# Group norm inside the chunks of the RWKV state scan, and the output projection in column halves

**Trace summary.** How to read it: one execution, slowest core, us unless ns; L and a number is a source line. 1 busy time by engine, 2 the same in 40 slices (tenths; PEclk the granted TensorE clock), 3 DMA queues, 4 the chain that set the end, 5 groups by cost and what they waited for, 6 DMA issues and landing times.

```text
span 1222.5 us, 22353 instructions
## 1 busy us (share of the span) xinstructions
PE 1082.8 (89%) x9697; PEld 990.6 (81%) x9697; DVE 579.1 (47%) x960; ACT 383.1 (31%) x683; POOL 195.1 (16%) x263
## 2 busy tenths in 40 slices
PE   5898899685998969899885798999999999999696
PEld 4898798574665558788773797999999999999596
DVE  2748783775567653524427626333333332221542
ACT  3433253445245532111113125222222221111531
POOL 9796602520000010400220000000000000000000
PEclk9898999897678899758797798999999999999899
DMA  7341347520070010000000121233233222233021
GB/s 208 86 104 54 103 124 242 153 60 1 1 224 19 1 51 3 2 2 2 2 24 19 52 85 54 79 94 104 74 99 104 73 92 95 96 95 104 1 70 70
DMA packets 82326, 89.44 MB, mean 73 GB/s; under 512 B 13407, under 2 KB 77093, under 8 KB 80821
## 3 DMA queue, kind: packets, MB, share of 16 engines
q1 hardware_dynamic: 74832, 65.12, 17.8%
q0 software_dynamic: 5616, 16.38, 4.2%
q10 hardware_dynamic: 1780, 6.52, 1.4%
HBM read 78.72 MB, written 11.37 MB: 74 GB/s over the span
## 4 chain that ended last, share of the span: by engine, by line
PE 69%; DVE 15%; POOL 6%; issue 4%; ACT 3%; DMA 2%; POOLq 1%; ACTq 0%; SPq 0%; DVEq 0%
PE psum L810 40%; PE psum L843 3%; PE psum L758 3%; PE psum L1210 2%; PE psum L1256 2%; PE psum L1239 2%; PE psum L1264 2%; PE psum L1086 2%; PE psum L1125 1%; POOL arena L579 1%; DMA ring<-in_w_in 1%; PE psum L1078 1%; PE psum L789 1%; POOL XR L582 1%; PE psum L1304 1%
## 5 line engine op out<-in xcount | busy, mean ns | idle before, releaser
L810 PE MATMUL psum<-x_hi,w_hi 128*128 128x260 f32 x960 | 274.9, 286 | 12.0 <-DVE x_lo L1932 6.2
L810 PE MATMUL psum<-x_lo,w_hi 128*128 128x260 f32 x960 | 274.2, 286 | 0.0
L810 PE MATMUL psum<-x_hi,w_lo 128*128 128x260 f32 x960 | 273.1, 285 | 0.0
L810 PEld LDWEIGHTS psum<-x_hi,w_hi 128*128 128x128 f32 x960 | 182.9, 190 | 13.2 <-DVE x_lo L1932 6.6
L810 PEld LDWEIGHTS psum<-x_lo,w_hi 128*128 128x128 f32 x960 | 183.2, 191 | 0.1
L810 PEld LDWEIGHTS psum<-x_hi,w_lo 128*128 128x128 f32 x960 | 183.2, 191 | 0.0
L1925 DVE TENSOR_TENSOR w_lo<-ring,w_hi 128x2048 fp32r<-128x2048 f32 (+1 forms) x42 | 94.1, 2241 | 186.2 <-ACT w_hi L1451 186.2
L1451 ACT ACTIVATE w_hi<-ring 128x2048 fp32r<-128x2048 f32 (+1 forms) x42 | 78.4, 1868 | 119.4 <-PE psum L810 119.4
L758 PE MATMUL psum<-ident,arena 128*128 128x128 f32 (+3 forms) x368 | 65.3, 320 | 45.6 <-DMA arena<-in_x_sample 9.2
L758 PEld LDWEIGHTS psum<-ident,arena 128*128 128x128 f32 (+3 forms) x368 | 47.4, 162 | 69.1 <-issue 13.2
L810 PE MATMUL psum<-act_hi,w_hi 128*128 128x260 f32 x352 | 99.6, 283 | 0.0
(11 more groups left out here) (403 smaller groups left out, 2045.7 us busy)
## 6 DMA issues: line engine op xcount, KB each, us to landing
ring<-in_w_gate SPq DMA_DIRECT2D x11, 1024.0 KB, 5.4
ring<-in_w_up SPq DMA_DIRECT2D x11, 1024.0 KB, 5.3
ring<-in_w_down SPq DMA_DIRECT2D x8, 1024.0 KB, 5.0
ring<-in_w_in SPq DMA_DIRECT2D x14, 512.0 KB, 5.3
rwkv_factors<-arena ACTq DMA_DIRECT2D x4, 1024.0 KB, 8.8
ring<-in_cmp_w SPq DMA_DIRECT2D x4, 1024.0 KB, 6.6
arena<-rwkv_factors SPq DMA_DIRECT2D x4, 1024.0 KB, 8.0
ring<-in_w_ple_gate SPq DMA_DIRECT2D x4, 1024.0 KB, 4.9
```

What stands on the lines that cost most here:

```text
L810: mm(pss[h][:, 0:hi - lo], w[:, k, j * P:(j + 1) * P], x[:, k0 + k, lo:hi], start=(start and k == 0 and i == 0), stop=(stop and last))\
```

**Timings so far.**

- median of three runs: 1237.83 us (1222.79 to 1237.92)
- the profiled execution, its own time: 1224.42 us
- its span, first to last instruction: 1222.5 us
- mean granted TensorE clock: 0.903
- busy: TensorE, DVE, ACT, POOL: 1082.8, 579.1, 383.1, 195.1 us

**Computes.**

```python
y = scan(...)                                   # 8 heads x 64, per token
mu = mean(y, over the 64 of a head); var = mean((y - mu) ** 2)
y = (y - mu) * rsqrt(var + GN_EPS) * ln_w + ln_b          # group norm
y = (y + bonus) * (sigmoid(gd) @ g2)                      # gate
x = x + concat(o_nsa, y) @ w_out                          # output projection, 1024 x 1024
x = x + (silu(rmsnorm(x) @ w_gate) * (rmsnorm(x) @ w_up)) @ w_down
```

**Modification.** The change does this:

1. The group norm goes by chunk of tokens (128 columns x four feature tiles, 512 columns together), and its steps for chunk c - 1 stand between the levels of chunk c. The mean is taken off by the matmul itself, with a matrix `centre` = identity - blk/64, and ACT squares and copies the result. The bias ln_b is added to the bonus rows beforehand. The decode tokens' norm and chunk 2's stand in chunk 3; chunk 3's own comes after the loop.
2. The output projection starts with the left column half (260 columns) of the first four output tiles. Input tiles 0 to 3 (attention) of that half have their own high part `o_hi0`, made in chunk 1.
3. DVE's sums for the decode state stand inside the levels of chunks 0 to 2 (after levels 32 of chunks 0 and 1, and after levels 4 of chunks 1 and 2), no longer at the chunks' ends.
4. The splitting of `wo` chunks 0 and 1 moves into chunk 3.

Cut to its core (pe, act, dve programs in this order; indentation reduced):

```diff
+def gn_means(c):
+    eng.wait_ge(*at(f"ye{c}"))
+    ps = open_(f"gm{c}")
+    mm(gn_bank(ps, c), centre, gn_y(c), start=True, stop=True)\
+        .then_inc(pe.done, pe.tick(f"gm{c}"))
+def gn_squares(c):
+    eng.wait_ge(*at(f"gsq{c}"))
+    ps = open_(f"gv{c}")
+    mm(gn_bank(ps, c), blk[:, :], gn_sq(c), start=True, stop=True)\
+        .then_inc(pe.done, pe.tick(f"gv{c}"))
+def gn_gates(c):
+    lo, n = GN_COLS[c]
+    ps = open_(f"gg{c}")
+    eng.wait_ge(*at("g2w"))
+    for f in range(4):
+        mm(ps[:, f * n:(f + 1) * n], g2w[:, f * P:(f + 1) * P], XR[:, 13, 1 + lo:1 + lo + n], start=True, stop=True)\
+            .then_inc(pe.done, pe.tick(*([f"gg{c}"] if f == 3 else ())))
+def decode_y():
+    eng.wait_ge(*at("ydt"))
+    ps = open_("yd")
+    for f in range(4):
+        turn_(ps[:, f * NB:(f + 1) * NB], ydt[:, f * P:(f + 1) * P], NB)\
+            .then_inc(pe.done, pe.tick(*(["yd"] if f == 3 else ())))
+def wo_first(m):
+    if m % 2 == 0:
+        eng.wait_ge(*at(("lo", ("wo", m // 2))))
+    wo_banks[m] = {0: open_(f"wo{m}h0", 2 + m)}
+    dense(f"wo{m}", ("wo", m // 2), m % 2, o_hi0, x_lo, 4, 0, stop=False, pss=wo_banks[m], wait=None if m else "olo", halves=(0,))
+wo_banks = {}
...
+        if c and n == 2:
+            gn_means(c - 1)
+        elif c and n == 8:
+            gn_squares(c - 1)
+        elif c and n == 32:
+            gn_gates(c - 1)
+        if last and n == 4:
+            decode_y()
+        elif last and n == 8:
+            gn_means(QT)
+        elif last and n == 16:
+            gn_squares(QT)
+        elif last and n == 32:
+            gn_gates(QT)
...
+    else:
+        wo_first(0)
...
+for m in range(1, 4):
+    wo_first(m)
+eng.wait_ge(*at("ye3"))
+ps = open_("gm3", 1)
+mm(gn_bank(ps, 3), centre, gn_y(3), start=True, stop=True)\
+    .then_inc(pe.done, pe.tick("gm3"))
 eng.wait_ge(*at("Hend"))
-eng.wait_ge(*at("ydt"))
+dense("wo0", ("wo", 0), 0, x_hi, x_lo, 4, 4, start=False, pss=wo_banks[0], wait="olo", halves=(0,), w0=4)
+eng.wait_ge(*at("gsq3"))
+ps = open_("gv3", 7)
+mm(gn_bank(ps, 3), blk[:, :], gn_sq(3), start=True, stop=True)\
+    .then_inc(pe.done, pe.tick("gv3"))
+for m in range(1, 4):
+    dense(f"wo{m}", ("wo", m // 2), m % 2, x_hi, x_lo, 4, 4, start=False, pss=wo_banks[m], halves=(0,), w0=4)
+ps = open_("gg3", 6)
...
-banks(range(8))
-eng.wait_ge(*at("g2w"))
-eng.wait_ge(*at("yall"))
-for f in range(5):
-    if f < 4:
-        for h, (lo, hi) in enumerate(HALFS):
-            ps = open_(f"gm{f}h{h}")
-            mm(ps[:, 0:hi - lo], blk[:, :], oT[:, 4 + f, lo:hi], start=True, stop=True)\
-                .then_inc(pe.done, pe.tick(f"gm{f}h{h}"))
-    if f:
-        eng.wait_ge(*at(f"gsq{f - 1}"))
-        for h, (lo, hi) in enumerate(HALFS):
...
+    mm(ps[:, f * P:(f + 1) * P], g2w[:, f * P:(f + 1) * P], XR[:, 13, 1 + 3 * P:1 + T], start=True, stop=True)\
+        .then_inc(pe.done, pe.tick(*(["gg3"] if f == 3 else ())))
...
-for c in range(4):
+for m, b in zip(range(4), (0, 1, 7, 2)):
+    wo_banks[m] = {1: open_(f"wo{m}h1", b)}
+    dense(f"wo{m}", ("wo", m // 2), m % 2, x_hi, x_lo, 4, 0, stop=False, pss=wo_banks[m], wait=None if m else "olo", halves=(1,))
+for m in range(4):
+    dense(f"wo{m}", ("wo", m // 2), m % 2, x_hi, x_lo, 4, 4, start=False, pss=wo_banks[m], wait=None if m else "olo", used=(m % 2 == 1), halves=(1,), w0=4)
+banks((6, 3, 4, 5, 0, 1, 7, 2))
+for c in (2, 3):
     eng.wait_ge(*at(("lo", ("wo", c))))
     for j in range(2):
-        dense(f"wo{2 * c + j}", ("wo", c), j, x_hi, x_lo, used=(j == 1), wait=None if c or j else "olo")
+        g = f"wo{2 * c + j}"
+        pss = {0: open_(f"{g}h0"), 1: open_(f"{g}h1")}
+        dense(g, ("wo", c), j, o_hi0, x_lo, 4, 0, stop=False, pss=pss, halves=(0,))
+        dense(g, ("wo", c), j, x_hi, x_lo, 4, 4, start=False, pss=pss, halves=(0,), w0=4)
+        dense(g, ("wo", c), j, x_hi, x_lo, pss=pss, used=(j == 1), halves=(1,))
...
+def gn_centre(c):
+    eng.wait_ge(*at(f"gm{c}"))
+    eng.activation(gn_sq(c), gn_bank(bank(f"gm{c}"), c), ACT.Square)\
+        .then_inc(ac.done, ac.tick(f"gsq{c}"))
+    eng.activation(gn_y(c), gn_bank(bank(f"gm{c}"), c), ACT.Copy)\
+        .then_inc(ac.done, ac.tick(("free", f"gm{c}")))
+def gn_root(c):
+    eng.wait_ge(*at(f"gv{c}"))
+    if c >= 2:
+        eng.wait_ge(*at({2: "gn0", 3: "gn4", 4: "gn1"}[c]))
+    eng.activation(gn_rs(c), gn_bank(bank(f"gv{c}"), c), ACT.Sqrt, scale=1.0 / HD, bias=eps[:, 1:2])\
+        .then_inc(ac.done, ac.tick(f"grt{c}", ("free", f"gv{c}")))
+def o_hi(k0, h, into=x_hi):
+    lo, hi = HALFS[h]
+    eng.activation(into[:, k0:k0 + 4, lo:hi], oT[:, k0:k0 + 4, lo:hi], ACT.Copy)\
+        .then_inc(ac.done, ac.tick(f"ohi{k0}h{h}"))
...
+        if c and n == 2:
+            gn_centre(c - 1)
+        elif c and n == 8:
+            gn_root(c - 1)
+        if c == 1 and n == 16:
+            o_hi(0, 0, o_hi0)
+        if c == QT - 1:
+            if n == 4:
+                eng.wait_ge(*at("yd"))
+                eng.activation(gn_y(QT), gn_bank(bank("yd"), QT), ACT.Copy)\
+                    .then_inc(ac.done, ac.tick(("free", "yd"), f"ye{QT}"))
+            elif n == 8:
+                gn_centre(QT)
+            elif n == 16:
+                gn_root(QT)
+                eng.wait_ge(*at("y2p"))
+                hi_of_chunk(("wo", 0))
+            elif n == 32:
+                hi_of_chunk(("wo", 1))
...
-eng.wait_ge(*at("wkt"))
+eng.wait_ge(*at("wk"))
 eng.wait_ge(*at("yd_sum1"))
-hi_of_chunk(("wo", 0))
-hi_of_input("o", lambda k: "wkt", tiles=range(4))
-for f in range(4):
-    if f >= 2:
...
-    if f == 0:
-        hi_of_chunk(("wo", 1))
-    if f >= 2:
-        hi_of_input("o", lambda k: f"yf{k - 4}", tiles=[4 + f - 2])
+eng.wait_ge(*at("yf2"))
+o_hi(4, 0)
+gn_centre(3)
+o_hi(0, 1)
+gn_root(3)
+eng.wait_ge(*at("yf3"))
+o_hi(4, 1)
 ac.end("rwkv")
 ac.stage("ffn")
-hi_of_input("o", lambda k: f"yf{k - 4}", tiles=[6, 7])
...
-    cp(XR[:, 8 + f, 1:1 + NT], XR[:, 4 + f, 1:1 + NT])\
+    ts(XR[:, 8 + f, 1:1 + NT], XR[:, 4 + f, 1:1 + NT], col("ln_b", f), None, ALU.add)\
+stt(out=centre, in0=blk[:, :], scalar=-1.0 / HD, in1=ident[:, :], op0=ALU.mult, op1=ALU.add)\
+    .then_inc(v_.done, v_.tick())
...
+def state_sum(kind, h):
+    eng.wait_ge(*at(f"{kind}_in{h}"))
+    eng.tensor_reduce((sa if kind == "sa" else yd)[:, h * 16:(h + 1) * 16], S2, AX.X, ALU.add)\
+        .then_inc(v_.done, v_.tick(f"{kind}_sum{h}"))
+def gn_scale(c, fs):
+    rs, y = gn_rs(c), gn_y(c)
+    eng.wait_ge(*at(f"grt{c}"))
+    for f in fs:
+        eng.reciprocal(rs[:, f, :], rs[:, f, :])\
+            .then_inc(v_.done, v_.tick())
+    eng.wait_ge(*v_.latest())
+    for f in fs:
+        stt(out=y[:, f, :], in0=y[:, f, :], scalar=col("ln_w", f), in1=rs[:, f, :], op0=ALU.mult, op1=ALU.mult)\
+            .then_inc(v_.done, v_.tick(f"gn{c}"))
+def gn_gate(c):
+    lo, n = GN_COLS[c]
+    eng.wait_ge(*at(f"gn{c}"))
+    tt(gn_y(c), gn_y(c), XR[:, 8:12, 1 + lo:1 + lo + n], ALU.add)\
+        .then_inc(v_.done, v_.tick())
+    eng.wait_ge(*v_.latest())
+    eng.wait_ge(*at(f"gg{c}"))
+    tt(gn_y(c), gn_bank(bank(f"gg{c}"), c), gn_y(c), ALU.mult)\
+        .then_inc(v_.done, v_.tick(("free", f"gg{c}"), f"yf{c}"))
+def o_lo(k0, h, high=x_hi):
+    lo, hi = HALFS[h]
+    eng.wait_ge(*at(f"ohi{k0}h{h}"))
+    tt(x_lo[:, k0:k0 + 4, lo:hi], oT[:, k0:k0 + 4, lo:hi], high[:, k0:k0 + 4, lo:hi].bitcast(F32), ALU.subtract)\
+        .then_inc(v_.done, v_.tick(*(f"olo{k}h{h}" for k in range(k0, k0 + 4))))
...
+        if c and n in (16, 32):
+            gn_scale(c - 1, (0, 1) if n == 16 else (2, 3))
+        if (c, n) in ((0, 32), (1, 32)):
+            state_sum("sa", c)
+        elif (c, n) in ((1, 4), (2, 4)):
+            state_sum("yd", c - 1)
+        if c == 1 and n == 32:
+            o_lo(0, 0, o_hi0)
+        if c == QT - 1 and n == 32:
+            gn_scale(QT, range(4))
+    if c == QT - 1:
+        lo_of_chunk(("wo", 0))
...
+    if c:
+        gn_gate(c - 1)
+    if c == QT - 1:
+        gn_gate(QT)
...
+    else:
+        lo_of_chunk(("wo", 1))
...
-    (kind, into), h = (("sa", sa), ("yd", yd))[c % 2], c // 2
-    eng.wait_ge(*v_.latest())
-    eng.wait_ge(*at(f"{kind}_in{h}"))
-    eng.tensor_reduce(into[:, h * 16:(h + 1) * 16], S2, AX.X, ALU.add)\
-        .then_inc(v_.done, v_.tick(f"{kind}_sum{h}"))
...
-centred(0)
-lo_of_chunk(("wo", 0))
-lo_of_input("o", tiles=range(4))
-centred(1)
-gated(0)
-centred(2)
-gated(1)
-centred(3)
-lo_of_input("o", tiles=[4])
-gated(2)
-lo_of_input("o", tiles=[5])
-gated(3)
-lo_of_input("o", tiles=[6, 7])
+o_lo(4, 0)
+o_lo(0, 1)
+gn_scale(3, (0, 1))
+gn_scale(3, (2, 3))
+gn_gate(3)
+o_lo(4, 1)
 v_.end("rwkv")
 v_.stage("ffn")
-lo_of_chunk(("wo", 1))
...
+for m in range(4):
+    wo_out(m, 0)
+for m in range(4):
+    wo_out(m, 1)
+    if m in (1, 3):
+        lo_of_chunk(("wo", m // 2 + 2))
+for m in range(4, KD):
+    for h in range(2):
+        wo_out(m, h)
+    if m == 5:
+        lo_of_chunk(("wg", 0))
```

99 lines of the change are left out of this document (33 added, 66 removed).

**Forecast.** TensorE bounds the chunks and projection, with DVE busiest in the group norm between. From 1224.4 us: tail -41.9 and +1.0, chunk starts -8.1, added chunk work +11.0, preparation +0.9, sum -37.1, giving 1187 us, range 1178 to 1196.

**After the run.** The changed kernel takes **1180.53 us** (median of 4 runs, 1178.88 to 1184.69), against 1230.5 us for the kernel before in the same session (4 runs, 1222.79 to 1237.92): ratio 0.96, 95% interval 0.9513 to 0.9686. The forecast was 1187, with a range of 1178 to 1196.

A forecast was written before the change was run, and what follows sets the result against it.

The forecast's parts named there:

- sign of being wrong: Granted clock in the chunks far from before's values, or DVE, not TensorE, busy throughout the first 20 us after y3.
- Step 1: Tail after chunk 3's y: 93.1 us falls to 51.2, gain 41.9, less 1.0 for half clock after a pause.
- The three waits: TensorE in the tail: 2.5 us before wo0's second half, 0.5 in the right halves, 1.2 before wo chunk 2.
- Rival C: A second wait in the tail, DVE's list or ACT late and the right halves standing still: +12, 1199 us; chance 13%.
- Step 2: Starts of chunks 1 to 3: gain 8.1 us with the sums gone, 2 of it clock in chunk 3.
- POOL's burst: Six passes, 13.5 us, meet the adds preparing chunk 1, gain there only 1.0; chunk 1's own burst falls in gaps.
- Step 3: Work the chunks take on: +3.4 in chunk 1, +1.7 in chunk 2, +5.9 in chunk 3, sum 11.0 us.
- before W: hidden: The gates on DVE (1.75 us) stand in a gap of 3.73 and cost nothing, up to 1.8 if W came early.
- the stall in chunk 3: TensorE waits before T of level 64 because DVE is late: 3.0 us (1 to 4.5).
- Rival A: The clock gains: chunk 1 runs like chunk 0, 20 us less, 1167 us; chance 22%.
- Step 4: Preparation ahead of the first product: four copies become adds, one instruction joins; +0.9 us (0.3 to 2.5).
- Rival B: The other kind of run, 15 us longer for reasons outside the change: median at 1202 us; chance 15%.

The follow-up runs named there:

- e6_wk_early: The changed kernel with the first products of wo2 and wo3 issued after gm3 and wk instead of before them; 1179.34 us.
- e1_sums: The kernel before with only the decode state sums moved, after levels 32 of chunks 0 and 1 and levels 4 of chunks 1 and 2; 1192.26 us.
- e7_gm_twice: The changed kernel with the group norm's mean product gm of chunks 0 to 2, and the decode one, computed twice; 1187.59 us.
- e3_fill: The kernel before with five extra fp32 matmuls of 512 columns ahead of the first T of chunks 1 to 3; 1214.61 us.
- e5_gg_late: The changed kernel with gate products gg of chunks 0 and 1 issued behind the products of unit 7 instead of before them; 1176.95 us.
- e2_sums_at_ends: The changed kernel with sa sums back at the ends of chunks 0 and 1, yd sums after levels 32 of chunks 1 and 2; 1195.3 us.
- e11_fill_w: e8_all with two extra fp32 matmuls of 512 columns just before W in chunks 0 and 3; 1157.69 us.
- e9_sums_early: e1_sums with the four state sums at the earlier places of e8_all; 1194.78 us.
- e8_all: The changed kernel with five moves: gg late, gm3 and wk early, wo chunk 0's split later, o_lo(0,0) later, state sums earlier; 1162.74 us.
- e12_gg_sums: The changed kernel with two of the moves of e8_all, gg late and the state sums early; 1165.92 us.
- e10_gg_back: e8_all with gg of chunks 0 and 1 back before the products of unit 7; 1169.95 us.

**Why the prediction was right, and where it was not.**

The tail and the chunks' starts came out as forecast, and the range held the time; the forecast was 6.5 us too high. The clock did not come out. The prediction named as a sign of being wrong a granted clock in the chunks far from 0.96, 0.54, 0.79 and 0.89; it was 0.84, 0.81, 0.84 and 0.91, and the 0.81 is far from 0.54. By its own steps, on the profiled runs:

| step | forecast | measured |
|---|---|---|
| 1. tail | -40.9 | -38.8 |
| 2. starts of chunks 1 to 3 | -8.1 | -7.8 |
| 3. what the chunks take on | +11.0 | +16.5 |
| clock inside the loop | in steps 2 and 3: -2.0 and +1.7 | -15.2 |
| 4. preparation | +0.9 | +4.3 |
| behind the norm | 0 | +1.6 |

That the sum fits so well is in good part luck. The forecast missed 15.2 us of clock that came back, and set the other terms 12.9 us too low (2.1, 0.3, 5.5, 3.4 and 1.6 by the rows); the two misses nearly cancel.

**Step 1** held. The three waits were foreseen to about 0.3 us each. The tail was 54.0 us and not 52.2 (51.2 + 1.0): the fp32 products gm3, gv3 and gg3 take 1.0 to 1.1 us each in place of 0.57 (some 1.4), and the clock behind the pause cost 1.6 in place of 1.0. In e6_wk_early both went together, the pause and the lost clock. Rival C's second wait did not come: a reciprocal of 128 columns took 0.88 us where the line through two rows gave 0.95.

**Step 2** held in its sum (8.10 to 0.33 us of idling), by luck in two terms. Its 8.1 was 6.1 of idling and 2.0 of clock in chunk 3, which did not come: chunk 3 lost 3.3 us before and 3.3 after. Of the idling I gave chunk 1 only 1.0 because of POOL's burst. The collision did not happen in the profiled run, where chunk 0 ran from W at 0.57, 15.9 us in place of 10.1, and so came to those adds after the burst. In e1_sums and e7_gm_twice chunk 0 had 1.00 there and the collision came, 4.64 us for two adds that take 1.39. The Trainium skill, "SBUF — State Buffer", section "Who interferes with whom", says that the second of the two engines is blocked until the first one's instruction ends. The 4.64 us agree: each of the two adds takes 2.32, as long as one pass of 2.35.

**Step 3** failed in a size and in a wait. Its 16.5 is worked out: the loop's net grew by 8.7 us, and 7.8 of idling went out of it. The size: I took four records as four matmuls and 0.57 us for 512 columns. It is two records to an fp32 matmul, 1.0 to 1.1 us for the first and 0.86 for one more (e7_gm_twice), so 3.1 us per chunk in place of 1.7. The filler of e3_fill shows it plainly: five matmuls are ten records and take 4.5 us. The earlier trace rows already had it: 1.15 us for a group norm product of 520 columns in two halves. The wait: the prediction put the gates into DVE's gap of 3.73 us "before W: hidden". That gap lies before DVE's copy of W, while TensorE computes W, and the gate has to be done before W starts, since W's bank was gg's: 1.88 and 1.04 us. I had priced who waits for DVE and not who waits for the bank that DVE reads. e5_gg_late shows it by taking it away. The wait of chunk 1 is the longer one for POOL's sake: the prediction had that burst meet `o_lo(0,0)` and the gate's add in "gaps", but the add took 1.32 us beside it, against 0.68 in chunk 2, and W waited for it. DVE, chunk 1 and chunk 2:

```profile
533.80 1.32 DVE L2560 TENSOR_TENSOR hT<-hT,XR 128x512 f32<-128x512 f32 x1
...
580.14 0.68 DVE L2560 TENSOR_TENSOR hT<-hT,XR 128x512 f32<-128x512 f32 x1
```

Against that, the stall in chunk 3 was 1.43 and not 3.0. The products (9.3 for 6.8), the waits (2.9) and the stall (-1.6) make 3.8 of the 5.5 us that were missed; the rest is not placed.

**The clock** was the largest miss. Rival A had 20 us for chunk 1, and in the profiled run it came: the clock lost 27.3 us in the row of chunk 1 in the earlier trace rows and 8.6 in that of the changed kernel, nearly 19 less. Chunk 0, which was to stay as it was, lost 5 us more, so the loop got 15.2 back. The step of the prediction that failed is its term for the clock at the chunks' starts: 2.0 in chunk 3 alone, and chunk 1 held at half clock. That the clock hangs on what TensorE does at a chunk's start is what e3_fill shows (filled, 13.6 us less lost), and from the other side e2_sums_at_ends (sums at the ends of chunks, 14.4 us more lost). Why the low clock lasts 3 us behind one pause and 55 behind another stays open. The Trainium skill, "TensorE: Matmul & The Clock Gate", section "What's actually happening", has it that the clock is throttled by default and that activity releases it. e3_fill (levels of chunk 1 at 0.96 with the filler, 0.51 without) and e11_fill_w (1.00 again at the end of the filler) agree. The runs don't bear out that a busy engine is enough: e9_sums_early had 15.90 us busy of 15.90 at 0.57. What stands before W seems to matter, and by which property is not settled.

**Step 4**: the adds took 1.69 us in place of 1.49 for four, and TensorE's wait there grew by 0.35 (4.36 to 4.71). The rest of the 4.3 is not the change's. In nine of the other kernels the first X, behind the same instructions or those of before, came between 457.8 and 460.3 us, against 463.4 in the profiled run of after. In e3_fill, e8_all and e9_sums_early it came at 463.7 to 464.0, so this is no matter of the edit. It isn't all loss either: in the changed kernel and these three the levels of chunk 0 ran at 1.00, in the others at 0.88 to 0.94.

Rival B, the other kind of run, cannot be seen in the changed kernel: its runs lie within 6 us of each other.

**What to carry to other kernels.**

Price a new operation by the time up to the next instruction and not by its count of records, and for each result in PSUM ask who gets that bank next and what frees it. Where TensorE bounds a loop and its clock moves, look for what stands right before each fall: filling pauses of 2 to 3 us gave 13.6 us back here for 6.6 of added work, and two throw-away matmuls in each of two chunks cost nothing net. One profiled run per kernel is thin ground for it, since the clock of unchanged code cost 5 us more in one run than in another in a single chunk. After each gain look at where the side engines' bursts now fall, for an earlier end of a chunk can put it under a burst that it used to miss.

**What the chip did that I had not expected.**

The granted clock falls in this loop with TensorE fully busy, at W (128 x 64 products) and the small ones behind it: 0.53 to 0.64 in most such halves, 14 to 18 us in place of 10. In ten halves gg stood right before the last T and W (chunks 1 and 2 of e5_gg_late, e8_all, e11_fill_w, e12_gg_sums) or throw-away products of 512 columns right before W (chunks 0 and 3 of e11_fill_w): nine ran at 1.00, the tenth at 0.93. Without either some ran at 1.00 (chunk 0 of the kernel before, of e1_sums and of e7_gm_twice, chunk 3 of e10_gg_back) and most did not, chunk 0 of the changed kernel among them, which has the same instructions as that of e7_gm_twice. Behind an idle time of 2.30 us in e1_sums the clock was low for about 3 us, and so it was behind one of 2.34 at chunk 2 of the kernel before; behind one of 2.35 at its chunk 1 it was low for 55. What decides between these was not found.
